# One more early table round, modulation rows loaded in pairs, and later layer norms done tile by tile

**Profile.** How to read it: one execution, slowest core, us unless ns; L and a number is a source line. 1 busy time by engine, 2 the same in 40 slices (tenths; PEclk the granted TensorE clock), 3 DMA queues, 4 the chain that set the end, 5 groups by cost and what they waited for, 6 DMA issues and landing times.

```text
span 3371.3 us, 44837 instructions
## 1 busy us (share of the span) xinstructions
PE 3150.0 (93%) x15685; PEld 2578.4 (76%) x15685; DVE 2470.2 (73%) x4554; ACT 1436.3 (43%) x2461; POOL 253.1 (8%) x237
## 2 busy tenths in 40 slices
PE   7998899989889999999999996898999899889998
PEld 4785556779889999999988874656888666578886
DVE  5998995779989968888888876866656666564344
ACT  5336664343334444444444453463323256543232
POOL 0000000000001023333322100000000000000000
PEclk9999999999999999999999998999999999999999
DMA  6242224633346789999999939312566422123232
GB/s 240 94 149 68 84 76 137 214 105 125 123 162 200 218 309 363 363 359 362 364 383 373 363 110 195 121 39 90 185 188 199 151 74 78 55 71 100 94 100 75
DMA packets 150568, 603.33 MB, mean 179 GB/s; under 512 B 16076, under 2 KB 25420, under 8 KB 133102
## 3 DMA queue, kind: packets, MB, share of 16 engines
q1 hardware_dynamic: 98208, 363.13, 31.3%
q0 software_dynamic: 34528, 207.11, 17.1%
q10 hardware_dynamic: 17646, 30.64, 3.5%
HBM read 549.95 MB, written 50.86 MB: 178 GB/s over the span
## 4 chain that ended last, share of the span: by engine, by line
PE 67%; DVE 20%; ACT 3%; DVEq 3%; issue 3%; DMA 3%; PEld 0%; ACTq 0%; PEldq 0%; SPq 0%; POOL 0%; POOLq 0%
PE ps L424 15%; PE ps L425 14%; PE ps L426 14%; PE ps L2712 5%; PE ps L2713 5%; PE ps L2711 5%; DVE w_lo L407 3%; DMA mod_in<-w_modr 2%; DVE mod_in L1450 2%; DVE nmax L1956 1%; DVE f_sb L1891 1%; DVE A L2082 1%; PE ps L2748 1%; ACT w_hi L402 1%; DVE Pm L1964 1%
## 5 line engine op out<-in xcount | busy, mean ns | idle before, releaser
L424 PE MATMUL ps<-RH,w_hi 128*128 128x512 f32 (+1 forms) x2464 | 928.7, 377 | 60.8 <-DVE RL L529 39.4
L407 DVE TENSOR_TENSOR w_lo<-raw,w_hi 128x1024 fp32r<-128x1024 f32 x535 | 655.1, 1225 | 358.9 <-ACT w_hi L402 345.6
L425 PE MATMUL ps<-RL,w_hi 128*128 128x512 f32 (+1 forms) x2464 | 913.1, 371 | 0.0
L426 PE MATMUL ps<-RH,w_lo 128*128 128x512 f32 (+1 forms) x2464 | 912.8, 370 | 0.0
L402 ACT ACTIVATE w_hi<-raw 128x1024 fp32r<-128x1024 f32 x535 | 564.7, 1056 | 599.5 <-PE ps L426 386.6
L424 PEld LDWEIGHTS ps<-RH,w_hi 128*128 128x128 f32 x2464 | 469.0, 190 | 143.0 <-issue 68.4
L425 PEld LDWEIGHTS ps<-RL,w_hi 128*128 128x128 f32 x2464 | 469.4, 190 | 59.5 <-issue 2.2
L426 PEld LDWEIGHTS ps<-RH,w_lo 128*128 128x128 f32 x2464 | 468.4, 190 | 58.7
L2713 PE MATMUL ps<-w_hi,WL 128*128 128x512 f32 x768 | 300.0, 391 | 0.0
L2712 PE MATMUL ps<-w_lo,WH 128*128 128x512 f32 x768 | 299.8, 390 | 0.0
L2711 PE MATMUL ps<-w_hi,WH 128*128 128x512 f32 x768 | 299.0, 389 | 0.0
(11 more groups left out here) (389 smaller groups left out, 4195.1 us busy)
## 6 DMA issues: line engine op xcount, KB each, us to landing
raw<-w_all SPq DMA_DIRECT2D x536, 512.0 KB, 3.8
mod_in<-w_modr SPq DMA_DIRECT2D x128, 512.0 KB, 4.3
peer_gate_scratch<-Gs POOLq DMA_DIRECT2D x12, 2048.0 KB, 12.1
GL<-peer_gate_scratch POOLq DMA_DIRECT2D x32, 768.0 KB, 7.3
act_scratch<-act_out ACTq DMA_DIRECT2D x72, 192.0 KB, 2.3
act_in<-act_scratch POOLq DMA_DIRECT2D x18, 768.0 KB, 9.2
mod_up<-w_mods SPq DMA_DIRECT2D x4, 2048.0 KB, 18.7
Tb<-bias_row_scratch POOLq DMA_DIRECT2D x32, 256.0 KB, 3.1
```

Of the source, the lines that this page charges most:

```text
L407: nc.vector.tensor_tensor(w_lo[j][:], raw[j][:], w_hi[j][:].bitcast(F32), ALU.subtract).then_inc(lo_done, 1)
L424: nc.tensor.matmul(out_ap, w_hi[slot][:, k, :], rh, start=start and x == 0, stop=False)
L425: nc.tensor.matmul(out_ap, w_hi[slot][:, k, :], rl, start=False, stop=False)
L426: last = nc.tensor.matmul(out_ap, w_lo[slot][:, k, :], rh, start=False, stop=stop and x == n - 1)
```

**Old kernel.**

| | before |
|---|---|
| time, median of 3 runs | 3374.35 us |
| the profiled execution: time / span | 3372.93 us / 3371.3 us |
| granted TensorE clock, mean | 0.973 |
| PE busy | 3150.0 us (93%) |
| DVE (VectorE) busy | 2470.2 us (73%) |
| ACT (ScalarE) busy | 1436.3 us (43%) |
| HBM read / written | 549.95 MB / 50.86 MB |

**Reference program.**

```python
def first_block(...):
    ...
    x = x + g1 * merge_branches(...)
    h2 = modulate(rms_norm(x, norm2_g[l]), sh2, sc2)
    x = x + g2 * peer_ffn(h2, w_pq[l], sub_keys[l], u_experts[l], v_experts[l])
    return rms_norm(x, final_g)

def peer_ffn(h, w_pq, sub_keys, u_tab, v_tab):   # 128 x 128 experts
    ...
        q = (xc @ w_pq).reshape(P_CHUNK, P_HEADS, 2, P_DK // 2)
        s = jnp.einsum('thpd,hpkd->thpk', q, sub_keys)
        s_top, i_top = lax.top_k(s, P_TOPK)
        cand = s_top[..., 0, :, None] + s_top[..., 1, None, :]
        best, ci = lax.top_k(cand.reshape(P_CHUNK, P_HEADS, P_TOPK * P_TOPK), P_TOPK)
        ...
        gate = jax.nn.softmax(best.astype(jnp.float32), axis=-1).astype(xc.dtype)
        act = jax.nn.gelu(jnp.einsum('thkd,td->thk', u_tab[expert], xc), approximate=False)
        return jnp.einsum('thk,thkd->td', gate * act, v_tab[expert])

def second_block(...):
    mod = jnp.einsum('bd,lde->lbe', jax.nn.silu(c), ada_w) + ada_b[:, None]
    for i in range(DEPTH_2):
        sh_t, sc_t, g_t, sh_c, sc_c, g_c = [m[:, None] for m in jnp.split(mod[i], 6, axis=-1)]
        h = x * (1.0 + sc_t) + sh_t
        y = _dsa_mixer(h, ...) if i == 0 else _diff_mixer(h, ...)
        x = _layer_norm(DN_ALPHA * x + (1.0 + g_t) * y, ln_g[i, 0], ln_b[i, 0])
        h = x * (1.0 + sc_c) + sh_c
        y = _sqrelu_mlp(h, mlp_w1[i], mlp_w2[i])
        x = _layer_norm(DN_ALPHA * x + (1.0 + g_c) * y, ln_g[i, 1], ln_b[i, 1])
    return x
```

**Patch.**

- One more round of the first table (19 instead of 18) is computed early, at the end of the retrieval; the fused part has 13 rounds instead of 14, and 86 instead of 90 gathered experts fall into it.
- The 16 modulation rows that are read during the indexer's input projection come two to a transfer (1 MB) into two buffers of their own.
- In the norms behind the residual sums, each tile is centred just ahead of its scaling; before, all eight were centred first. The products that keep the scaled X for the residual (`dve_kept`) move from the end of the norm into the differential attention's first pair and into the first half of the MLP.
- The first projection behind such a norm takes three units abreast, tile by tile, where it took two (the differential attention and both MLPs).
- In front of some waits TensorE does 13, 14 or 28 matmuls of 128x128 whose result nobody reads (`pe_turning`).
- In the differential attention ScalarE's order of evacuations and weight copies ahead of the first pair is changed.

```diff
...
 R_UP = R_PQ + 10
-R_G = R_UP + 5
+R_G = R_UP + 6
 R_F = R_G + GI + 1
-R_DSA_IN = R_F + 46
+R_DSA_IN = R_F + 45
 R_DSA = R_DSA_IN + 2
...
 CHUNK_ROUNDS = NK // RING
-EARLY = 12 + GI
+EARLY = 13 + GI
 LATE = CHUNK_ROUNDS - EARLY
...
 MLP_MODS = OUT_MODS + 16
+MOD_TWOS = (MLP_MODS - OUT_MODS) // 2
...
-DOT_FUSED = 90
+DOT_FUSED = 86
 DOT_AT = {**{4 + k * (2 * FUSED - 4) // DOT_FUSED: k for k in range(DOT_FUSED)},
...
+        mod_two = [at(125.5 + 50 + 8 * x, f"mod_two{x}", [P, 2, D]) for x in range(2)]
         mod_up = [at(kb, f"mod_up{q}", [P, 2, MOD_UP * P]) for q, kb in enumerate((72, 88, 125.5 + 17, 125.5 + 63))]
...
-        def pe_pair(pe, r, b, pairs, ready):
-
-            pe.wait_ge(lo_done, RING * r + 2)
+        def pe_abreast(pe, r, banks, pairs, ready):
+
+            pe.wait_ge(lo_done, RING * r + len(banks))
             for k in range(8):
                 ready(k)
-                for j in range(2):
-                    ins = product(j, (k,), bank(b + j), pairs[k:k + 1], start=(k == 0), stop=(k == 7))
+                for j, b in enumerate(banks):
+                    ins = product(j, (k,), bank(b), pairs[k:k + 1], start=(k == 0), stop=(k == 7))
                     if k == 7:
                         ins.then_inc(unit_done, 1)
-        def pe_fresh(pe, tl, r, b, pairs):
+        def pe_pair(pe, r, b, pairs, ready):
+
+            pe_abreast(pe, r, (b, b + 1), pairs, ready)
+
+        def pe_fresh(pe, tl, r, banks, pairs):
             def ready(k):
                 tl["lo"] += 1
                 pe.wait_ge(norm_lo, tl["lo"])
-            pe_pair(pe, r, b, pairs, ready)
+            pe_abreast(pe, r, banks, pairs, ready)
...
                 nc.vector.tensor_tensor(src(k), src(k), rinv[:], ALU.subtract).then_inc(centred, 1)
+            tl["cen"] += KC
             dve.drain()
...
+        def pe_turning(b, n):
+
+            for _ in range(n):
+                nc.tensor.matmul(bank(b, P), ones[:], ident[:], start=True, stop=True)
+
         def pe_split(pe, r, j, b, pairs, middle, start=True, stop=True):
...
             pe_spread(pe, tl, 6, 6, 7)
+            pe_turning(3, 13)
         def out_mods(u):
-            return 0 if u == 0 else 2 if u >= 7 else 1
+            return 0 if u in (0, 15) else 2 if u in (2, 4, 6) or u >= 8 else 1
...
             sp.wait_ge(acc_done, NS)
-            for x in range(2):
-                modulation(OUT_MODS + x, x)
-            n = OUT_MODS + 2
+
+            def modulation_two(q):
+
+                n = OUT_MODS + 2 * q
+                if q >= 2:
+                    sp.wait_ge(modx_used, n - 2)
+                sp.dma_start(mod_two[q % 2][:], w_modr[n:n + 2].rearrange("c p d -> p c d")).then_inc(
+                    mod_landed[q % 2], 16)
+
+            for q in range(2):
+                modulation_two(q)
             for u in range(RING + 3, 4 * RING):
                 weights(R_DSA_IN + u // RING, u % RING)
-                for x in range(2):
-                    if n < MLP_MODS:
-                        modulation(n, n % 2)
-                        n += 1
+                if u - RING - 1 < MOD_TWOS:
+                    modulation_two(u - RING - 1)
             with sp.Fori(R_DSA_IN + 4, R_MLP1 + 1) as r:
...
-            hi_ahead(act, *unit_at(1, 0, 0))
             key_out(0)
             query_out(0)
+            hi_ahead(act, *unit_at(1, 0, 0))
+            value_out(0)
+            exponentials(0)
             hi_ahead(act, *unit_at(1, 0, 1))
-            exponentials(0)
+            flipped(0)
             hi_ahead(act, *unit_at(1, 0, 2))
-            value_out(0)
-            flipped(0)
             for p in range(PAIRS):
...
                         act_early(r + 1 + x, 2 * i - 2 + x, c)
-            for x in range(4):
+            for x in range(5):
                 for c in range(RING):
...
                     pick(RING * i - RING + j, R_PQ + 3 * i - 2, k0, k1, breaks)
-            for j, (k0, k1, breaks) in enumerate(((0, 1, 3), (1, 8, 15), (8, 9, 3), (9, 16, 15))):
+            for j, (k0, k1, breaks) in enumerate(((0, 1, 3), (1, 10, 15), (10, 11, 3), (11, 20, 15))):
                 pick(12 + j, R_UP, k0, k1, breaks)
...
             tl["mean"] += 3
+            tl["cen"] += final + 3
+            inverse = bank(7 if which == 0 else 6)
             for k in range(KC):
-                v.tensor_tensor(xk(k), xk(k), bank(6 if which == 0 else 1), ALU.subtract)
+                v.tensor_tensor(xk(k), xk(k), bank(6 if which == 0 else 1), ALU.subtract).then_inc(centred, 1)
+                if k == 0:
+                    if (layer, which) == (0, 1):
+                        dve_modulated(dve, layer, which)
+                    dve.wait_ge(sums_done, tl["mean"] + 1)
+                if k >= 2 and not last:
+                    dve_low(dve, tl, rhk, rlk, k - 2, T)
+                dve.wait_ge(centred, tl["cen"] + k + 1)
+                dve_scale(dve, tl, xk, k, T, inverse)
+            tl["cen"] += KC
+            tl["mean"] += 1
+            if not last:
+                for k in range(KC - 2, KC):
+                    dve_low(dve, tl, rhk, rlk, k, T)
+
+        def dve_kept(dve, c, b, k):
+
+            nc.vector.scalar_tensor_tensor(xk(k), xk(k), col("ln_g", c + k), bank(b), ALU.mult, ALU.mult)
             dve.drain()
-            if (layer, which) == (0, 1):
-                dve_modulated(dve, layer, which)
-            dve.wait_ge(sums_done, tl["mean"] + 1)
-            tl["mean"] += 1
-            inverse = bank(7 if which == 0 else 6)
-            if last:
-                dve_scaled(dve, tl, xk, KC, T, inv=inverse)
-            else:
-                dve_scaled(dve, tl, xk, KC, T, rhk, rlk, inv=inverse)
-
-                for k in range(KC):
-                    v.scalar_tensor_tensor(X[:, k, :], X[:, k, :], col("ln_g", c + k), inverse,
-                                           ALU.mult, ALU.mult)
-                dve.drain()
-                for k in range(KC):
-                    v.tensor_scalar(X[:, k, :], X[:, k, :], col("ln_b", c + k), ALPHA, ALU.add, ALU.mult)
+            nc.vector.tensor_scalar(xk(k), xk(k), col("ln_b", c + k), ALPHA, ALU.add, ALU.mult)
...
+            def kept(p, n):
+                for k in (2 * n, 2 * n + 1):
+                    if p == 0:
+                        dve_kept(dve, 8, 6, k)
+
             def inverse(p):
...
                 normalised(u)
+                kept(p, 0)
                 if more:
                     lo_ahead(dve, *unit_at(1, p + 1, 0))
                 biased(u + 2)
                 normalised(u + 1)
+                kept(p, 1)
                 if more:
                     lo_ahead(dve, *unit_at(1, p + 1, 1))
                 biased(u + 3)
                 normalised(u + 2)
+                kept(p, 2)
                 if p:
                     inverse(p - 1)
                 normalised(u + 3)
+                kept(p, 3)
                 if more:
...
                 if n < MODX_N:
-                    dve_mod(dve, n % 2, n // 2 + 1, MODX[:, n:n + 1], crow3)
+                    dve_mod(dve, n % 2, (n - MOD_TWOS) // 2 + 1, MODX[:, n:n + 1], crow3)
                 tl["mod"] += 1
...
                                     ALU.subtract).then_inc(L["hl"], 1)
+                    if i == 0 and 1 <= n <= KC:
+                        dve_kept(dve, 16 * a, 7, n - 1)
                 for n in range(16):
...
                 lo_ahead(dve, R_DSA_IN + n // 4, n % 4)
+                if n == 0:
+                    dve.wait_ge(crow_in, 64)
+                dve.wait_ge(mod_landed[n % 2], 16 * (OUT_MODS // 2 + n // 2 + 1))
                 for x in range(2):
                     m = tl["mod"]
-                    if m == OUT_MODS:
-                        dve.wait_ge(crow_in, 64)
-                    dve_mod(dve, m % 2, m // 2 + 1, MODX[:, m:m + 1], crow2)
+                    row = mod_two[n % 2][:, x, :]
+                    v.scalar_tensor_tensor(row, row, 1.0, crow2[:], ALU.mult, ALU.mult,
+                                           accum_out=MODX[:, m:m + 1]).then_inc(modx_used, 1)
                     tl["mod"] += 1
...
-            pe_fresh(pe, tl, R_DIFF, 2, main)
-            vals(0, 0)
+            pe_fresh(pe, tl, R_DIFF, (2, 3, 7), main)
             scores(0)
-            vals(0, 4)
             flip(0)
...
                     if i == 0 and n == 0:
-                        pe_fresh(pe, tl, r0, 0, main)
-                    elif i or n > 1:
+                        pe_fresh(pe, tl, r0, (0, 1, 2), main)
+                    elif i or n > 2:
                         pe_unit(pe, r0 + i * 8 + n // 4, n % 4, n % 4, main).then_inc(unit_done, 1)
...
             main = slab(RH, RL)
-            pe_fresh(pe, tl, R_IN, 0, main)
+            pe_turning(6, 14)
+            pe_fresh(pe, tl, R_IN, (0, 1), main)
             for j in range(2, RING):
...
                 if n == 0:
-                    pe_fresh(pe, tl, R_PW, 0, slab(VH, VL))
```

(22 more changed lines are left out.)

**Estimate beforehand.** PE's waits in the indexer and norms, and PE's own work in the never-idle fused part, were taken as limits. 3374 - 21 - 14 - 7 = 3332, and small clock gains make it 3329 us; range 3306 to 3352 us.

**Outcome.** New time over old: 0.9832, so faster.

The changed kernel takes 3317.6 us (median of 4 runs, 3316.91 to 3322.56) against 3375.65 us (3369.84 to 3380.05); the ratio is 0.9832, 95% interval 0.9814 to 0.985, so about 57 us less (51 to 63). The profiled execution took 3318.15 us, its span is 3316.5 us.

What follows compares the result with a forecast made beforehand.

Steps and rivals of the forecast that it cites:

- Rows: Indexer's input projection: four modulation rows in flight instead of two, loop ending near 2050 instead of 2077; 21 us less.
- Norms: Later norms: tile-wise centring, a third unit abreast and dummy matmuls shorten PE's waits and hold the clock; 14 us less.
- Table round: Fused part loses four up units, 16.6 us; retrieval takes back 9 us and DMA 1 us; net 7 us less.
- The rival, 3385 us: Fused part DMA-bound, deferred products delay DVE 10 us, rows still meet bias transfer: about 3385 us; slower given 0.02.

**Why the prediction was right, and where its sizes were off.**

Forecast were 3329 us and a gain of 45; measured were 3317.6 us and a gain of 57. **The time went from three places, none of which is a saving of work: 18 to 21 us from the indexer's stage, where TensorE and VectorE waited for modulation rows, 19 to 26 us from the waits in and around the later norms and the half clock behind them, and 9 to 13 us from a table round moved to where TensorE had been idle.**

- **Rows (forecast 21 us).** The step said that four rows in flight instead of two let the loop over 16 rows end near 2050 instead of 2077, ahead of the bias table's transfer. It ended at 2043.2, from a start that was itself 11 us earlier, and TensorE's wait for the indexer's ReLU fell from 28.4 to 6.7 us, 21.7 less. The mechanism is shown by two runs. With only the bias table's 5.2 MB sent behind the rows, the kernel before got 12.9 us faster (3362.5 us); the changed kernel with single rows in the same four places took 3318.9 us, as long as with pairs. So order and depth did it, not the pairing. The step left out that the transfer, 54 to 55 us long wherever it is put, meets something else next: a weight's transfer now takes 19.39 us instead of about 4. The stage took 17.8 us less all the same, and 21.2 less in a variant that leaves it as it is and has 18 early table rounds.
- **Norms (forecast 14 us, dummies included).** This term was set too low. The stretches that hold the later norms lost 7.5, 10.4 and 10.4 us and the one in front of the indexer 1.3, and the end behind the output's first transfer grew by 3.8: 26 us. By the same rows it is 19 us in the variant with 18 early rounds, and by removal, with all tiles centred first again the kernel took 17.9 us more and without the dummy matmuls 8.6 us more. The step's "three or so microseconds" of each norm were right: without the dummies three waits of TensorE for low parts are 3.4 to 3.5 us instead of 6.8 to 7.9. But it set them against 39.4 us of such waits in six, of which only these three, 21.5 us, lie in norms that are now done tile by tile. The 39.4 us fell to 28.3 by that, and to the 5.3 of the changed kernel because dummies stand in the waits. What the step named but gave no price of its own is the clock. Around the end of the first layer norm's wait the granted clock was 0.50 for 6 us in the kernel before, and without the dummies a matmul took 0.43 us instead of 0.23 for 3.6 us; with both changes neither is seen, and the mean clock rose from 0.973 to 0.985. The third unit abreast is not a large part: with two the kernel took 3321.9 us, 4.3 more.
- **Left out of the sum.** The changed order of ScalarE's work ahead of the differential attention's first pair had no term. In the kernel before TensorE waited 5.7 us there for one copy of the queries; that wait is gone in every variant of the changed kernel, and the other waits in the differential attention grew by 3 to 4 us. This order was not tried alone, so its share of the norms' 19 to 26 us stays open.
- **Table round (forecast net 7 us).** The step took four up units at half of an 8.3 us chunk, 16.6 us, out of a part where TensorE is never idle; measured are 16.9. It gave 9 us back in retrieval and 1 for DMA; retrieval and gates grew by 7 to 8 us (7.6 from the kernel before, 6.9 from the changed kernel with 18 rounds), and DMA took nothing that shows, at 370 GB/s instead of 359. With 18 rounds in the changed kernel the time was 13.3 us longer, of which these stretches explain 10.
- **The rival, 3385 us.** It needed the fused part to become DMA-bound, the moved products to delay VectorE, and the rows to meet the bias table still. The first and third did not happen. The moved products were not tried alone; in the stretches that hold them the kernel got faster, so they cost less than the norms gave.
- The effects taken away one at a time (17.8 by the trace, 17.9, 8.6, 13.3 us) come to 57.6 us beside the 57 measured. They overlap (centring all first also lets the clock fall), and each is uncertain by some us, so the match is in part luck and no proof that nothing else acts.

**What to carry to other kernels.**

When a chain ends in one abnormal wait for a small transfer, look for a large one that was issued just before it: moving that one is an edit of one line, and the next thing it delays has to be looked for too. A wait of TensorE is priced with the half-speed stretch behind it: here 1.6 us behind a wait of 3.4 at one site, and 8.6 us of the kernel at six. And a wait that has been filled with dummy matmuls has left the wait view but not the kernel, so the gain is read from the time and not from that view. Work moved out of a stage that one engine fills completely into one where that engine idles returned its full length there (16.9 us) and cost less than half of it where it went (6.9 to 7.6).

**What the runs showed of the hardware that was not expected.**

- A broadcast from 16 partitions to DRAM of 5.2 MB took 54.8 us, 96 GB/s, and the DMA share over that time, other transfers included, was 0.94. A 512 KB load within it on another queue took 19.84, 19.39 and 19.35 us in three kernels, where such a load otherwise lands in about 4. For the first of these the cause is shown: with the broadcast sent later that load took 4.41 us.
- Two halves of 512 KB, each asked for when its place is free, kept VectorE waiting 1.7 us where transfers of 1 MB made it wait 6.9 us (4.6 to 7.2 in other profiles), with the same places and the same bytes; the kernels' times did not differ.
- The profile's mean clock over one and the same stretch was 0.99 in one kernel (506.4 us long) and 0.97 in two others (510.8 and 512.5 us) that leave it untouched, with waits within 1 us of each other; differences of that size between two profiles need the runs' medians beside them.
